# Eighteen low halves of weight pieces move from GpSimd to VectorE

**Profile.** One profiled execution on the slowest core, in us unless ns is written; L12 is line 12 of the kernel. 1 busy time (PEld: TensorE's weight loads), 2 busy tenths in 40 slices (PEclk: granted clock), 3 DMA queues, 4 the chain that ended last, 5 costly groups with the idle time before them and its releaser, 6 DMA issues. The chain is left out here.

```text
span 1362.5 us, 21361 instructions
## 1 busy us (share of the span) xinstructions
PE 1273.4 (93%) x8515; PEld 1175.8 (86%) x8515; DVE 854.2 (63%) x1122; ACT 665.7 (49%) x914; POOL 130.3 (10%) x157
## 2 busy tenths in 40 slices
PE   5999998897899999989989979999989998899998
PEld 5999997776799999769979779999889887899997
DVE  4555555677644555645685657666768967576666
ACT  5444444372544444545551255555567654555554
POOL 4000000312100000111243210000010000000000
PEclk9999999896899999979989979999989999899999
DMA  9755554312455554443421435555543325365530
GB/s 315 268 186 185 186 157 150 111 63 93 139 185 186 185 185 157 126 168 125 155 90 34 139 124 175 186 186 194 186 150 130 124 93 170 109 203 188 183 135 32
DMA packets 139419, 209.72 MB, mean 154 GB/s; under 512 B 9924, under 2 KB 101314, under 8 KB 139344
## 3 DMA queue, kind: packets, MB, share of 16 engines
q1 hardware_dynamic: 136080, 198.86, 44.2%
q0 software_dynamic: 2976, 9.23, 2.2%
q10 hardware_dynamic: 288, 0.59, 0.1%
HBM read 207.61 MB, written 1.05 MB: 153 GB/s over the span
## 5 line engine op out<-in xcount | busy, mean ns | idle before, releaser
L277 DVE TENSOR_TENSOR wlo<-raw,whi 128x1024 fp32r<-128x1024 f32 x362 | 424.7, 1210 | 121.6 <-ACT whi L272 121.2
L292 PE MATMUL psum<-xh,whi 128*128 128x256 f32 x1696 | 487.4, 287 | 6.5 <-DVE wlo L277 3.0
L293 PE MATMUL psum<-xl,whi 128*128 128x256 f32 x1696 | 485.4, 286 | 0.0
L294 PE MATMUL psum<-xh,wlo 128*128 128x256 f32 x1696 | 485.1, 286 | 0.0
L272 ACT ACTIVATE whi<-raw 128x1024 fp32r<-128x1024 f32 x380 | 379.6, 1042 | 129.6 <-PE psum L294 129.6
L292 PEld LDWEIGHTS psum<-xh,whi 128*128 128x128 f32 x1696 | 331.2, 195 | 9.8 <-issue 6.4
L293 PEld LDWEIGHTS psum<-xl,whi 128*128 128x128 f32 x1696 | 331.2, 195 | 1.5
L294 PEld LDWEIGHTS psum<-xh,wlo 128*128 128x128 f32 x1696 | 331.0, 195 | 0.0
L292 PE MATMUL psum<-whi,xh 128*128 128x512 f32 (+2 forms) x336 | 133.9, 398 | 13.6 <-DVE xl L315 7.8
L292 PE MATMUL psum<-whi,hidh 128*128 128x512 f32 x360 | 140.6, 391 | 0.0
L293 PE MATMUL psum<-wlo,hidh 128*128 128x512 f32 x360 | 140.5, 390 | 0.0
(11 more groups left out here) (323 smaller groups left out, 1219.7 us busy)
## 6 DMA issues: line engine op xcount, KB each, us to landing
raw<-in_ffn_w_up SPq DMA_DIRECT2D x132, 512.0 KB, 5.0
raw<-in_ffn_w_down SPq DMA_DIRECT2D x88, 512.0 KB, 4.4
raw<-in_ffn_w_gate SPq DMA_DIRECT2D x44, 512.0 KB, 4.1
raw<-in_c_w_in SPq DMA_DIRECT2D x32, 512.0 KB, 4.5
raw<-in_ab_w_in SPq DMA_DIRECT2D x28, 512.0 KB, 4.7
raw<-in_w_in SPq DMA_DIRECT2D x18, 512.0 KB, 4.0
raw<-in_w_out SPq DMA_DIRECT2D x8, 512.0 KB, 5.1
raw<-in_ple_w_gate SPq DMA_DIRECT2D x8, 512.0 KB, 4.0
```

The source lines that it names most:

```text
L277: nc.vector.tensor_tensor(lo, r, hi.bitcast(F32), ALU.subtract).then_inc(lo_done, 1)
L292: nc.tensor.matmul(pe_out, sh, mh, start=start, stop=False, skip_group_check=True)
L293: nc.tensor.matmul(pe_out, sh, ml, start=False, stop=False, skip_group_check=True)
L294: return nc.tensor.matmul(pe_out, sl, mh, start=False, stop=stop, skip_group_check=True)
```

**Starting point.**

| what | value |
|---|---|
| median of 3 runs | 1364.61 us (1360.7 to 1365.5) |
| profiled execution, its own time | 1364.27 us |
| its span | 1362.5 us |
| busy PE / DVE / ACT / POOL | 93% / 63% / 49% / 10% |
| low half on VectorE (L277), 362 of them | mean 1210 ns |
| low half on GpSimd (L284), 18 of them | 2347 to 3255 ns, median 2392 |
| TensorE idle before its turn of attention (L922 at 262.12) | 4.87 us, ended by VectorE L907 |
| granted TensorE clock, 299 to 321 us (levels of mix0) | 0.70; PE busy 12.06 us, DVE 21.86 us |
| granted clock, 696 to 710 us (ab) | 0.90; PE busy 9.96 us, DVE 12.30 us |

**Computes.**

```python
    # first block
    aq, ak, av, gq, gk, gv, glr, gog = split_cols(n @ w_in[i])
    ...
    gla_o = rmsnorm(gla_o, gla_out_norm[i]) * jax.nn.silu(gog.reshape(B, S, GLA_HEADS, GLA_DV))
    h = h + jnp.concatenate([attn_o, gla_o], axis=-1) @ w_out[i]
    # second block
    m_q, m_k, m_v, m_o, m_i, m_f, g_q, g_k, g_v, g_gate, g_a, g_b = jnp.split(u @ w_in, AB_SPLIT_IDX, axis=-1)
    ...
    sol = lax.linalg.triangular_solve(a_mat, rhs, left_side=True, lower=True, unit_diagonal=True)
    ...
    y = jnp.concatenate([y_m, y_g], -1).astype(u.dtype)
    return y @ w_out
```

**Modification.**

`pool_split_lo` and its calls are removed. VectorE makes the 18 low halves with `split_lo`, at these places in its own sequence. Its waits for GpSimd's pieces are gone as well; the arithmetic is the same.

```diff
--- before.py
+++ after.py
@@ -275,13 +275,6 @@
             dve.wait_ge(hi_done, p + 1 + 2 * RING * i)
             r, hi, lo = piece_of(p, shape)
             nc.vector.tensor_tensor(lo, r, hi.bitcast(F32), ALU.subtract).then_inc(lo_done, 1)
-
-        def pool_split_lo(pool, p, shape=(4, 512)):
-
-            pool.wait_ge(lo_done, p)
-            pool.wait_ge(hi_done, p + 1)
-            r, hi, lo = piece_of(p, shape)
-            nc.gpsimd.tensor_tensor(lo, r, hi.bitcast(F32), ALU.subtract).then_inc(lo_done, 1)
 
         def weights(p, a, b):
             return (whi[:, p % RING, 0:a * b].rearrange("p (a b) -> p a b", a=a),
@@ -1222,6 +1215,7 @@
                     dve_g_exponents(dve, n + 2)
                 if n in (5, 6):
                     dve_turn(dve, "mix0o", n - 5, 0, n - 5)
+            out_splits(split_lo, dve, "mix0o", (0,))
             for n in range(levels - 2, levels + 1):
                 dve_g_put(dve, n)
 
@@ -1282,8 +1276,6 @@
 
         def pool_mix0(pool):
             pool_a(pool)
-            for k in (2, 3):
-                pool_split_lo(pool, piece_at("mix0", 3) + k)
             pool.wait_ge(*after("a.eT21"))
             nc.gpsimd.memset(arena[:, 7296:8320], 0.0).then_inc(*steps.did("pool", "g.at0"))
             pool.wait_ge(*after("g.sil1"))
@@ -1291,8 +1283,6 @@
             eight = sil.rearrange("p t (k d) -> p (t k) d", d=P)
             nc.gpsimd.tensor_tensor(eight, eight, spread["gla_out_norm"].unsqueeze(1).broadcast_to([P, 8, P]), ALU.mult)\
                 .then_inc(*steps.did("pool", "g.silg"))
-            for k in range(4):
-                pool_split_lo(pool, piece_at("mix0o", 0) + k, (2, D))
             pool.wait_ge(*after("g.oss"))
             pool_rstd(pool, "g.or", g_ss, 8, P, g_r)
 
@@ -1358,8 +1348,9 @@
             dve_a_rows(dve)
             dve_g_k(dve)
             dve_a_turned(dve)
+            splits(split_lo, dve, M(3), which=(2,))
             dve_g_rank(dve)
-            dve.wait_ge(lo_done, M(4))
+            splits(split_lo, dve, M(3), which=(3,))
             splits(split_lo, dve, M(4), which=(0,))
             dve_g_alpha(dve)
             splits(split_lo, dve, M(4), which=(1,))
@@ -1377,8 +1368,7 @@
                 dve_g_exponents(dve, n + 2)
             dve_a_out(dve)
             dve_g_levels(dve)
-            dve.wait_ge(lo_done, piece_at("mix0o", 0) + 4)
-            out_splits(split_lo, dve, "mix0o", (4, 5))
+            out_splits(split_lo, dve, "mix0o", (1, 2, 3, 4, 5))
             dve_g_out(dve)
             for t in range(NT):
                 dve_turn(dve, "mix0o", t, 1, 6 + t)
@@ -1743,8 +1733,6 @@
                 .then_inc(*steps.did("dve", done))
 
         def pool_delta(pool):
-            for k in range(3):
-                pool_split_lo(pool, ab_p["mo"] + k)
             for name, ss, count, r in (("m", m_ss, P, m_r), ("dk", k_ss, 1, k_r), ("dq", q_ss, 1, q_r)):
                 pool.wait_ge(*after(f"{name}.ss"))
                 pool_rstd(pool, f"{name}.rr", ss, 8, count, r)
@@ -1756,11 +1744,6 @@
                 pool.wait_ge(*after(name))
                 nc.gpsimd.tensor_tensor(by_t(a), by_t(a), g[:, at:at + 512].unsqueeze(1).broadcast_to([P, NT, 512]), ALU.mult)\
                     .then_inc(*steps.did("pool", done))
-                if name == "m.sig":
-                    for k in range(3):
-                        pool_split_lo(pool, ab_p["dg"] + k)
-            for k in range(6):
-                pool_split_lo(pool, 2 * first_slot["abo"] + k, (2, D))
             pool.wait_ge(*after("d.ss"))
             pool_rstd(pool, "d.r", d_ss, 8, P, d_r)
 
@@ -1908,6 +1891,7 @@
             nc.vector.tensor_copy(dS, bank(1)).then_inc(*steps.did("dve", "d.S"))
             for t in range(NT):
                 dve_turn(dve, "abo", t, 0, 6 + t)
+            out_splits(split_lo, dve, "abo", (2,))
             dve.wait_ge(*after("d.kSp"))
             dve.wait_ge(*after("beg"))
             nc.vector.tensor_tensor(four(u1), four(bank(2)), wide(beg), ALU.mult).then_inc(*steps.did("dve", "d.ks"))
@@ -1922,8 +1906,10 @@
             dve.wait_ge(*after("d.o1p"))
             dve.wait_ge(*after("d.qs"))
             nc.vector.tensor_tensor(m, m, bank(4), ALU.add).then_inc(*steps.did("dve", "d.o1"))
+            out_splits(split_lo, dve, "abo", (3,))
             dve.wait_ge(*after("d.osq"))
             nc.vector.tensor_reduce(d_ss, d_sq.rearrange("p (k d) -> p k d", d=P), AX_X, ALU.add).then_inc(*steps.did("dve", "d.ss"))
+            out_splits(split_lo, dve, "abo", (4,))
             dve.wait_ge(*after("d.r"))
             m4 = mix[:, :, 512:1024].rearrange("p t (k d) -> p t k d", k=4)
             nc.vector.tensor_tensor(m4, m4, spread_heads(d_r), ALU.mult).then_inc(*steps.did("dve", "d.n"))
@@ -2056,9 +2042,10 @@
             dve_m_out(dve)
             S("dv", (2, 3))
             dve_conv_rest(dve, "dq")
+            S("mo", (0, 1))
             dve_m_sums(dve)
+            S("mo", (2,))
             dve_conv_rest(dve, "dv")
-            dve.wait_ge(lo_done, ab_p["mo"] + 3)
             S("mo", (3,))
             dve_row_sums(dve, "dk", arena[:, 9216:10240], k_ss)
             dve_m_norm(dve)
@@ -2074,16 +2061,18 @@
             nc.vector.tensor_tensor(mix[:, :, 0:512], mix[:, :, 0:512], by_t(arena[:, 9216:10240]), ALU.mult)\
                 .then_inc(*steps.did("dve", "m.gate"))
             dve.wait_ge(*after("m.gate"))
+            S("dg", (0,))
             dve_delta_matrices(dve)
             dve_delta_prep(dve)
-            dve.wait_ge(lo_done, ab_p["dg"] + 3)
-            S("dg", (3,))
+            S("dg", (1, 2, 3))
             for n in range(len(SOLVE)):
                 dve_delta_level(dve, n)
+                if n in (2, 3):
+                    out_splits(split_lo, dve, "abo", (n - 2,))
             dve_delta_out(dve)
+            out_splits(split_lo, dve, "abo", (5,))
             for t in range(NT):
                 dve_turn(dve, "abo", t, 1, 6 + t)
-            dve.wait_ge(lo_done, 2 * first_slot["abo"] + 6)
             out_splits(split_lo, dve, "abo", (6, 7))
             first_pieces(split_lo, dve, "ffn2", (0, 1))
 
```

**Estimate beforehand.** TensorE was taken to bound most of the kernel, but to wait on VectorE where the change acts. The terms 9 + 0.5 + 1 = 10.5 us led from 1364.6 to 1354 us, 8 times in 10 between 1349 and 1360.5.

**After the run.** Change in run time: -1.2%.

| | before | after |
|---|---|---|
| median | 1362.65 us (4 runs, 1360.13 to 1365.5) | 1346.43 us (4 runs, 1344.12 to 1347.94) |
| profiled execution, its span | 1364.27 us, 1362.5 us | 1346.27 us, 1344.5 us |
| busy PE / DVE / ACT / POOL | 1273.4 / 854.2 / 665.7 / 130.3 us | 1265.7 / 856.5 / 665.5 / 87.0 us |

The kernel became faster by 16.2 us: the ratio is 0.9882, with a 95% interval of 0.9859 to 0.9904. The forecast was 1354 us (1349 to 1360.5), so the direction was right and the size too small.

A forecast was written before the change was run, and what follows sets the result against it.

The forecast's parts named there:

- The waits: Both mixers: TensorE waits less for VectorE operations stretched beside GpSimd; about 9 us gained in the first, 0.5 us in the second.
- In the levels: First mixer: four stretched products cost 2 us each; 8 us come back, less about 1 us for a piece put ahead.
- Ahead of the attention turn: First mixer: two stretched VectorE operations end a 4.87 us wait of TensorE; 4 us come back.
- the piece put behind it: First mixer: the two pieces that now follow the attention turn return about 2 us of its gain.
- the wait of 2.8 us ahead of the solve: Second mixer: stretched operations delay the triangular start, where TensorE waits 2.84 us; 3 us come back.
- the abo pieces: Second mixer: one delays a solve level and one the product d.ks, 1.2 us each; the others fit waits.
- TensorE's clock: Shorter waits may keep TensorE's clock high (0.70 in the levels), worth 1 to 2 us; 1 us in the sum.
- The other side: Late pieces hold TensorE at each new place and postpone the next feed-forward stage's loads: 1368 us; chance of slower 0.05.

**Why the forecast had the direction and mechanism right, and the size too small.**

The forecast was 1354 us; 1346.4 us was measured, 16.2 us below the kernel before instead of 10.5.

Some names: a piece is 128x1024 of a weight matrix, and its low half is the subtraction wlo that was moved. The turn of attention is TensorE's transposes in the first mixer, the levels are the seven steps of that mixer's gated linear attention. The solve is the triangular solve of the second mixer, and abo its output projection.

**The main cause of the gain** is that VectorE no longer stands still while GpSimd reads SBUF. GpSimd needed 2.4 us for a low half, and each VectorE operation with both inputs in SBUF that began beside one in the levels and ahead of the turn ended only after it: products of 0.42 us took 2.46 us, a 128x512 product 2.85 instead of 0.69 us. This is shown by putting back on GpSimd 18 subtractions of the same size whose results nobody uses, with all low halves left on VectorE: 1364.45 us against 1346.43 us without them, ratio 1.003 (1.001 to 1.0049) to the kernel before, so all of the gain was lost. That the low halves are ready sooner is not the cause in the first mixer: they took 1.2 us each in that run too, and the mixer took 100.44 us, as before (100.15 us), and not 86.83 us. With memsets of the same tile in place of the subtractions, which only write, the time stayed at 1344.26 us. By this the trace agrees with the Trainium skill, "SBUF — State Buffer", section "Who interferes with whom": a VectorE instruction with two SBUF inputs contends with a GpSimd instruction that reads SBUF and not with one that only writes. The page also calls this contention an exclusive lock, in which the order of issue decides who blocks: here the VectorE product that started at 303.68 us, beside a GpSimd low half that had started at 303.22 us, took 2.46 us.

**The waits were sized well.** The forecast was 9 us less waiting in the first mixer and 0.5 us in the second. The first mixer and the second as windows of the trace (columns: window, its length, then busy time and count of PE, PEld, DVE, ACT and POOL, granted clock, DMA share, GB/s), before:

```profile
249.65:349.80 100.15, 82.75 (x475) 71.29 (x475) 76.75 (x114) 43.98 (x79) 20.95 (x10) 0.85 0.21 67
...
666.30:776.37 110.07, 103.49 (x697) 94.75 (x697) 76.75 (x101) 36.34 (x43) 44.44 (x25) 0.95 0.26 84
```

and after:

```profile
249.20:336.03 86.83, 78.78 (x475) 67.76 (x475) 70.87 (x121) 43.91 (x79) 6.06 (x4) 0.92 0.23 76
...
652.01:758.52 106.51, 101.01 (x697) 92.31 (x698) 84.84 (x114) 36.27 (x43) 16.06 (x13) 0.99 0.27 87
```

TensorE's idle time, the length less its busy time, fell from 17.4 to 8.05 us (9.35 us) and from 6.6 to 5.5 us (1.1 us). The waits of the first mixer that carry it, before (columns: who waited for whom, us in total, times, longest):

```profile
PE psum L1187 <- DVE arena L1154: 9.9, 4, 5.2
PE psum L922 <- DVE arena L907: 4.9, 1, 4.9
```

and after:

```profile
PE psum L1180 <- DVE arena L1147: 3.0, 4, 1.0
PE psum L285 <- DVE wlo L277: 1.8, 1, 1.8
...
PE psum L915 <- DVE arena L900: 0.7, 1, 0.7
```

In the levels 6.9 us came back (forecast: 8 less 1). Ahead of the attention turn 4.2 us came back (forecast: 4), and the piece put behind it holds TensorE for 1.8 us (forecast: 2). In the second mixer the wait of 2.8 us ahead of the solve is gone, and of the abo pieces one holds a solve level (0.7 us) and one the product with the state (its wait grew from 0.6 to 1.6 us); the forecast was 1.2 us each.

**The term that was mis-sized is TensorE's clock.** The forecast put it at 1 us in the sum ("worth 1 to 2 us"); between the two profiled executions it was 6.5 us. That number is what remains of the two mixers' 16.9 us when 10.4 us of idle time are taken off: for the same number of matmuls TensorE's busy time fell by 4.0 us in the first mixer and by 2.5 us in the second. After the 4.87 us wait at the turn TensorE had run the next 27 matmuls in 6.76 us at a granted clock of 0.64; now, at 1.00, it needs 4.69 us (2.1 us). In the levels its busy time fell by 1.1 us (clock 0.59 to 0.64) and behind them by 0.8 us (0.92 to 0.96). At the start of the solve, 8.29 us at 0.64 became 5.63 us at 1.00 (2.7 us). The windows of the changed kernel (columns as above; 1.00 is 2.4 GHz throughout, and less is a mean of the two levels, 1.2 and 2.4 GHz):

```profile
257.50:263.98 6.48, 4.69 (x27) 3.62 (x27) 5.06 (x7) 2.92 (x3) 0.00 (x0) 1.00 0.11 15
298.89:315.39 16.50, 14.22 (x96) 13.40 (x96) 14.69 (x29) 6.36 (x8) 0.00 (x0) 0.64 0.00 1
315.39:336.03 20.64, 19.07 (x96) 16.10 (x96) 16.56 (x18) 5.90 (x7) 2.75 (x2) 0.96 0.49 159
689.11:695.99 6.88, 5.63 (x38) 4.94 (x37) 5.54 (x8) 6.06 (x6) 0.00 (x0) 1.00 0.53 173
```

Together these are 6.6 us, within 0.2 us of the 6.5 us. That the low clock belonged to the idle stretches, and was not set by something else there, was tested by letting TensorE of the old kernel multiply zeros in them: with VectorE's stretched operations unchanged the turn's 27 matmuls took 4.41 us at 1.00, and the kernel took 1357.17 instead of 1360.41 us, 0.9967 (0.9946 to 0.9988) of its time. For the levels this shows nothing: their granted clock was still 0.64 after the change (0.59 before), though no wait there was longer than 1.02 us. All the numbers for a better estimate stood in the trace of before: the matmuls of 0.63 us instead of 0.39 us right behind both waits. The forecast named the effect, read the clock in the levels alone, and did not count these matmuls.

How large the term is depends on the execution. Over 21 executions the kernel before took 1355.93 to 1357.09 us at a mean granted clock of 0.965 to 0.966, and 1363.8 to 1365.48 us at 0.955 to 0.957, with a third group between; the profiled one took 1364.27 us at 0.956. The changed kernel kept 0.966 to 0.968. So where the kernel before had almost the clock of the changed one, it was about 10 us slower, which is what the idle time accounts for, and the clock added up to 8 us to that. If the 10.4 us of idle time hold for the medians too, the clock's part is an estimated 5.8 us of the 16.2 us, and 3.6 us of the 14.0 us by which the changed kernel lies below the median of the 21 executions, 1360.41 us. It was too small in the forecast by either. In which stages the clock differed between these executions is open, as only one of them was profiled.

**The other side did not come.** Late pieces that hold TensorE and postpone the loads of the next feed-forward stage were to lead to 1368 us. The stretch from the first mixer to the middle of the second shortened by 0.5 us (316.50 to 315.98 us), so late loads, if there were any, cost nothing there.

**One cost was not foreseen.** The fifth abo piece was placed into a wait of 2.07 us for GpSimd's reciprocal roots and should have been free. The operation that follows now starts 2.97 us after the sums (745.99 to 748.96 us), 0.9 us later than it had. GpSimd's first step there took 0.20 us before; now it begins beside the piece and ends with it:

```profile
746.08 1.10 POOL L315 TENSOR_SCALAR small<-small 128x8 f32<-128x8 f32 x1 [30.23 <-DVE small L1911]
747.26 1.66 POOL L318 TENSOR_TENSOR small<-small 128x8 f32<-128x8 f32 x1
```

```profile
745.90 1.22 DVE L277 TENSOR_TENSOR wlo<-raw,whi 128x1024 fp32r<-128x1024 f32 x1
```

By these times the blocking goes both ways. The kernel before had the same in its first mixer: there this step took 1.10 us beside a low half of VectorE (338.08 and 337.90 us). That the overlap causes it is read from the times and wasn't tried by itself. TensorE was busy with products throughout, and from the sums to the first operation behind the mixer the kernel needs 13.75 us instead of 13.50.

**What to carry to other kernels.**

Work given to a slow, idle engine is not free if it reads what a busy engine reads: look in the timeline for operations of one form whose length differs by a factor where the other engine works, and price the move by those, not by the 2.4 or 1.2 us of the piece itself. When a change removes a wait of TensorE, add to the wait what the matmuls behind it lose to the lower clock: here the waits of 4.87 and 2.84 us cost 2.1 and 2.7 us more in the profiled execution. That part varies between executions of one kernel, so run the kernel before many times and look at the granted clock of each before sizing it from one trace.

**What the runs showed of the hardware that was not expected.**

- GpSimd's memsets of 128x1024 (6.14 us for six) left VectorE's two-input operations beside them at 1.22 us, while subtractions of the same size stretched a 128x256 product from 0.42 to 2.00 us.
- A GpSimd operation on 128x8 elements took 1.10 instead of 0.20 us beside a VectorE low half of 1.22 us, and ended with it.
- Behind a wait of 2.84 us the next 9.50 us, with a second wait of 1.21 us in them, ran at a granted clock of 0.64. With 2.97 us of matmuls on zeros in the first wait, the same matmuls ran at 1.00.
- The same kernel, unchanged, ran at a mean granted clock of 0.955 to 0.966 from one execution to the next, and took 1365.48 to 1355.93 us with it.
